# Eight experts ranked by load: four with 128 token columns in split precision, four with 64 in plain fp32

### Which function is being tuned?

```
logits = t @ router                      # 256 tokens, 8 experts
top_v, top_i = lax.top_k(logits, 2)
top_p = softmax(top_v)                   # two experts per token
for e in range(8):
    y = y + gate[:, e:e + 1] * ((silu(t @ w1[e]) * (t @ w3[e])) @ w2[e])
```

### Which lines change?

The experts are ranked by the number of their tokens, and eight places are run in a fixed order, wide and narrow in turn: the fullest expert, the fifth, the second, the sixth, and so on. The four fullest go to wide places, which work as before, with 128 token columns and split products. The four emptiest go to narrow places, with 64 columns: their weights are not split, and PE multiplies the raw fp32 pieces. The 64 columns use one half of the array's columns, so each product is made for two halves of the weight columns, one in each half of the array, with the results in partitions 0 to 63 and 64 to 127. The second run is made when an expert has more tokens than its place holds.

The ring in the expert stage has 10 slots where it had 7; the high buffers are 4 where they were 7. Which expert sits in which place is known when VectorE has ranked the counts (`places`); it writes the numbers to `place_i`, and SyncE reads them before it issues the first load of the stage. Before, the loads of the first expert were issued ahead of the router. The loops over the experts are written out.

```
-RING, RING_EXPERT = 5, 7
-HIGH_MIX, HIGH_DENSE, HIGH_EXPERT = 2, 4, 7
+RING, RING_EXPERT, RING_OVER = 5, 10, 7
+HIGH_MIX, HIGH_DENSE, HIGH_EXPERT, HIGH_OVER = 2, 4, 4, 3
...
+PLACE_RANK = [0, 4, 1, 5, 2, 6, 3, 7]
+WIDE = [True, False, True, False, True, False, True, False]
...
-        for n in range(RING * (rounds + 1), FIRST_EXPERT + RING):
+        for n in range(RING * (rounds + 1), FIRST_EXPERT):
...
         drained(sp, 1, "out1b")
+        sp.wait_ge(sem("placed"), 1)
+        for i in range(EXPERTS):
+            expert = sp.value_load(place_i[0:1, i:i + 1], min_val=0, max_val=EXPERTS - 1)
+            for j in range(EXP_PIECES):
+                n = FIRST_EXPERT + i * EXP_PIECES + j
+                load_placed(expert, j, n, n - RING_EXPERT if n >= FIRST_EXPERT + RING_EXPERT else None)
...
+                if wide:
+                    ins = mm(pb[4 + half][:, :], pickT[:, tsl(tt)], yexp[:, half * 512:half * 512 + 512], start=True, stop=True)
+                else:
+                    hs = slice(64 * half, 64 * half + 64)
+                    ins = mm(pb[4 + half][:, :], pickT[hs, tsl(tt)], yexp[hs, 0:512], start=True, stop=True)
...
+        def narrow_up(tag, first, k, g):
...
+                for kk in range(2):
+                    n = first + 4 * g + 2 * w + kk
+                    arrived(n)
+                    for c in range(4):
+                        for half in range(2):
+                            ins = smm(pb[b][64 * half:64 * half + 64, 256 * w:256 * w + 256], hsel[:, 4 * kk + c, :],
+                                      raw(n).rearrange("p (k n) -> p k n", n=512)[:, c, 256 * half:256 * half + 256],
+                                      kk == 0 and c == 0, kk == 1 and c == 3)
...
+        def narrow_down(tag, first, o):
...
+                    for half in range(2):
+                        ins = smm(pb[4][64 * half:64 * half + 64, :], actT[:, at, :],
+                                  raw(n).rearrange("p (k n) -> p k n", n=D)[:, k, half * 512:half * 512 + 512],
+                                  b == 0, b == EXP_BLOCKS - 1)
...
+        def hsel_whole(tag, k):
+            for b in range(2):
+                ve.wait_ge(sem(tag + "gathered"), k * 3 + (b + 1))
+                ins = tt_(hsel[:, 4 * b:4 * b + 4, :], pb[2 + b][:, 0:256].rearrange("p (a b) -> p a b", a=4),
+                          g_ffn[:, 4 * b:4 * b + 4].unsqueeze(2).broadcast_to([P, 4, 64]), ALU.mult)
```

### Where does the old version spend its time?

How to read it: one execution, slowest core, us unless ns; L and a number is a source line. 1 busy time by engine, 2 the same in 40 slices (tenths; PEclk the granted TensorE clock), 3 DMA queues, 4 the chain that set the end, 5 groups by cost and what they waited for, 6 DMA issues and landing times.

```text
span 1929.6 us, 26082 instructions
## 1 busy us (share of the span) xinstructions
PE 1854.0 (96%) x9836; PEld 1541.7 (80%) x9836; DVE 1414.5 (73%) x1400; ACT 1100.3 (57%) x1044; POOL 28.6 (1%) x17
## 2 busy tenths in 40 slices
PE   7999999899999999998999999999999999999997
PEld 6977676899879776866788887888878878888785
DVE  4765855555536567655889888898889888898886
ACT  4544413544435445134677676676776867677664
POOL 0000100000000001100000000000000000000000
PEclk9989999899989899998999999999999999999999
DMA  7423213455634233132989989899899898998984
GB/s 268 154 87 131 88 66 109 157 189 193 227 133 173 88 131 109 44 108 96 379 343 372 353 345 348 338 377 350 344 353 370 347 346 339 372 354 345 348 336 167
DMA packets 65218, 471.63 MB, mean 244 GB/s; under 512 B 7232, under 2 KB 7232, under 8 KB 8320
## 3 DMA queue, kind: packets, MB, share of 16 engines
q1 hardware_dynamic: 64784, 469.05, 64.2%
q0 software_dynamic: 368, 1.65, 0.2%
HBM read 469.62 MB, written 1.05 MB: 244 GB/s over the span
## 4 chain that ended last, share of the span: by engine, by line
PE 87%; DVE 8%; ACT 2%; issue 2%; DMA 1%; SPq 0%; DVEq 0%; ACTq 0%
PE bank L519 74%; DVE arena L1537 3%; PE bank L1112 2%; DVE ring_a_r L1537 1%; PE bank L1158 1%; PE bank L1150 1%; DVE xn L1537 1%; PE bank L879 1%; ACT high_a L1226 1%; DVE arena L1543 1%; PE bank L872 1%; PE bank L794 1%; PE bank L736 1%; DMA smalls<-small 1%; PE bank L738 0%
## 5 line engine op out<-in xcount | busy, mean ns | idle before, releaser
L1537 DVE TENSOR_TENSOR ring_a_r<-ring_a,high_a 128x2048 fp32r<-128x2048 f32 x178 | 404.1, 2287 | 161.6 <-ACT high_a L1226 161.5
L1226 ACT ACTIVATE high_a<-ring_a 128x2048 fp32r<-128x2048 f32 x178 | 337.4, 1914 | 133.2 <-PE bank L519 113.2
L1537 DVE TENSOR_TENSOR ring_a_r<-ring_a,high_expert 128x2048 fp32r<-128x2048 f32 x144 | 323.1, 2285 | 29.2 <-ACT high_expert L1226 29.2
L1226 ACT ACTIVATE high_expert<-ring_a 128x2048 fp32r<-128x2048 f32 x144 | 269.7, 1918 | 18.3 <-DMA ring_a<-stream 18.1
L519 PE MATMUL bank<-high_expert,hsel_h 128*128 128x512 f32 x640 | 256.8, 401 | 0.4 <-DVE ring_a_r L1537 0.4
L519 PE MATMUL bank<-high_expert,hsel_l 128*128 128x512 f32 x640 | 249.7, 390 | 0.0
L519 PE MATMUL bank<-ring_a_r,hsel_h 128*128 128x512 f32 x640 | 249.2, 389 | 0.0
L1537 DVE TENSOR_TENSOR ring_b_r<-ring_b,high_expert 128x2048 fp32r<-128x2048 f32 x96 | 216.1, 2285 | 8.3 <-ACT high_expert L1226 8.2
L1226 ACT ACTIVATE high_expert<-ring_b 128x2048 fp32r<-128x2048 f32 x96 | 180.2, 1912 | 17.9 <-DMA ring_b<-stream 17.9
L519 PE MATMUL bank<-hT_h,ring_a_r 128*128 128x256 f32 (+1 forms) x592 | 169.1, 286 | 0.0
L519 PE MATMUL bank<-high_a,hT_h 128*128 128x512 f32 (+1 forms) x416 | 164.9, 396 | 0.8 <-issue 0.8
(11 more groups left out here) (324 smaller groups left out, 3281.4 us busy)
## 6 DMA issues: line engine op xcount, KB each, us to landing
ring_a<-stream SPq DMA_DIRECT2D x347, 1024.0 KB, 4.8
ring_b<-stream SPq DMA_DIRECT2D x96, 1024.0 KB, 4.8
consts<-const SPq DMA_DIRECT2D x1, 1254.5 KB, 7.7
resid<-x SPq DMA_DIRECT2D x1, 1024.0 KB, 5.2
y<-xn SPq DMA_DIRECT2D x2, 512.0 KB, 2.6
smalls<-small SPq DMA_DIRECT2D x1, 824.5 KB, 11.2
smalls<-small POOLq DMA_DIRECT2D x1, 824.5 KB, 6.0
arena<-final_g POOLq DMA_DIRECT2D x1, 512.0 KB, 4.1
```

What stands on the lines that cost most here:

```text
L1226: a(high(n), raw(n), ACT.Copy).then_inc(sem("split_hi"), 1)
L1537: return v.tensor_tensor(o, i0, i1, op)
```

### How fast was the old version?

| | us |
|---|---|
| runs | 1927.82, 1929.12, 1932.63 |
| median of the runs | 1929.12 |
| profiled execution, its span | 1929.6 |
| PE busy with matmuls | 1854.0 (96%) |
| VectorE busy | 1414.5 (73%) |
| ScalarE busy | 1100.3 (57%) |
| GpSimd busy | 28.6 (1%) |
| moved by DMA | 471.63 MB, mean 244 GB/s |

### What happened to the run time?

The edit saved 6.2% of the run time.

The changed kernel takes **1809.1 us** (median of 4 runs, 1807.4 to 1811.6), the kernel before, timed beside it, 1928.5 us: a ratio of 0.9379, 95% interval 0.9366 to 0.9392. The profiled execution's span is 1805.6 us; the same execution counts 1807.4 us among the four runs, the lowest of them, since a run's time here is some 1.8 us above its span. The forecast was 1800 us, with a range of 1768 to 1850.

A forecast was written before the change was run, and what follows sets the result against it. It took PE's matmuls to bound the kernel, with transfers next. Start 917.3, first wide 121.4, narrow 88, three pairs of 221.4 and end 14.5 gave 1805; the DMA's count gave 1798; forecast 1800 us, range 1768 to 1850.

The forecast's parts named there:

- Narrow expert: Expert stage, narrow places: 0.107 us per 256-column instruction, 84.7 us of PE against 125.2, 88 us with the DMA's limit.
- Wide: Expert stage, wide places: PE keeps its work, 124 us each, plus 1.7 us for a clock drop after the gap.
- Narrow to wide: Start of each later wide place: PE idles 7.7 us for landing, ScalarE's split, VectorE's split and the token low halves.
- Start: Start of the expert stage: loads wait for the ranking, so the first matmul comes 4.8 us later, at 917.3.
- End: After the last matmul: 14.5 us instead of 15.8, as the narrow last expert copies 512 columns and scatters by halves.
- Four high buffers: Wide places: 4 high buffers instead of 7 cost nothing; 3 us per expert allowed if VectorE's slack breaks.
- DMA: Expert loads: 2.49 us a piece at 421 GB/s, 8.9 us lost per wide place at the full ring, 1798 us total.
- SyncE waits for PE only late in wide places: Sign expected in the changed kernel's profile: SyncE's load queue waits for PE's slots only late in wide experts.
- the one at 388 GB/s: Rival on expert loads: the full DMA rate doesn't hold, 2.70 us a piece, 1833 to 1838 us; chance 0.14.
- the one at 357: Rival on expert loads: they are at their limit already, about 357 GB/s, 1915 us; chance 0.03.
- The clock never fell inside a narrow expert: Answers a rival: PE's clock halves in narrow experts, about 165 us each, 2085 us in all; chance 0.06.
- The serial halves: Rival on narrow products: the two array halves run one after the other, 2053 us; chance 0.03.

The follow-up runs named there:

- the grouped order: The changed kernel with its four wide places first and its four narrow ones behind them: 1829.8 us, 0.9486 of the kernel before the change.
- the clock held: The changed kernel with seven unread products on PE ahead of each of the three later wide places: 1801.5 us, 0.9336 of the kernel before the change.
- the run without the wait for the ranks: The changed kernel with SyncE loading experts in a fixed order right for these inputs, without reading the ranks: 1808.8 us, 0.9368 of the kernel before.

### Why was the prediction right?

The time, 1809.1, lies 0.5% above the 1800 forecast, and the mechanism is the one put first: half of PE's work leaves four experts, then PE (wide) and the DMA (narrow) bind in turn, and the ring joins them. By its steps:

- **Narrow expert, 0.107 us per instruction, 84.7 us of PE, 88 us in all.** In the trace of the changed kernel eight instructions of the up part repeat every 0.863 us, 0.108 each, the down part when dense takes 1.717 us a piece (1.72 predicted), and a place takes 87.6 to 89.1 us. Right, and for the reason given: PE sets the pace until the pieces in hand are used up, then the DMA does. In the first narrow place PE waits only for the last eight pieces, from 1108.3 us on; the ring of 7 and the grouped order show the same.
- **Wide, 124 + 1.7 for the clock.** 125.5 to 126.6; with the clock held, 124.1. The clock's cost was taken from the first gather; it falls on the first matmuls, and is 2.05 us, not 1.7. The first wide place, put at 121.4 us, took 123.2, with 3.4 us at half clock; in the run without the wait for the ranks, where the clock stayed at 1.00 there, it took 121.8.
- **Narrow to wide, 7.7 us.** 6.83 to 6.91. The four steps were named in their order; PE's last piece ends 1.94 us after its start, not 1.72, and the eight token steps take 2.15 us, not 2.28.
- **Start, 4.8 us.** 5.3 by the ranks' time: index 3.0 us behind the ranks' copy (3.7 predicted), first load 1.2 us later (1), landing 4.7 us after that (4.8).
- **End, 14.5 us.** 15.0, from 1790.65.
- **Four high buffers at nothing.** 1839.3 with seven against 1837.7 with four, both in a ring of 7: shown.
- **DMA, 2.49 us a piece, 8.9 us lost per wide place, in all 1798.** The loss was mis-sized. The pieces come every 2.45 us at best, yet from the start of a later wide place to that of the narrow one behind it 46 pieces land (3 in hand at the start, 7 at the end) in 126.2 us (the mean of three), so 126.2 - 46 x 2.45 = 13.5 us are lost. The ring's lead was 7 and 3, where 8 and 3.8 were worked out. The price of a piece made up for some of it: 2.45 is the median in the changed kernel, and within the narrow places, where a few pieces take 2.5 to 3.8 us, the mean is 2.50 to 2.53, close to the 2.49. Taking 1800 between this count and the sum over PE's path (1805) moved the forecast away from the better of the two: the profiled execution has 1805.6. That this sum fits to within 1 us is in part luck: the start came 2.1 us sooner than its 917.3, as the ranks came sooner in this execution, and the first wide place took 1.8 us more.
- **SyncE waits for PE only late in wide places.** This sign did not come. SyncE waits at all 326 loads behind the first ten, in a narrow place too: for 65.6 of the 87.5 us from 1259.8 to 1347.3, while the DMA's share is 1.01. Loads issued there land some 15 us later, behind others in the queue, so a wait of SyncE for a slot does not show that the DMA stands idle.

Of the rivals, the one at 388 GB/s and the one at 357 fall with 426 GB/s over 800 us. The Trainium skill, DMA: Bandwidth & Descriptors, has both figures: some 358 GB/s as one core's share (Specifications) and 425 measured for one core alone with 16 MB (Bandwidth); the second agrees with this trace, and the sum that the first would have given, 1912, does not. The clock never fell inside a narrow expert (1.00 in all four). The serial halves did not happen, not even when written one after the other.

### What carries over to other kernels?

When one engine's work is cut until another limit is level with it, alternate the pieces that each limit binds and give the buffer between them the memory: the same eight places take 21 us more when grouped and 29 us more with three ring slots fewer, while the later start of the loads costs some 2 us in the profile and nothing that the runs can tell. Of a saving on the engine that binds, ask who takes over: one more narrow expert took 40 us from PE and 11 from the kernel. And count what a wait costs behind its end too: a gap of 7 us cost 2 us more through the clock.

### What did the runs show of the hardware?

- Matmuls on the two column halves of the array do not keep the program's order among each other: with eight instructions per half in a row, a later piece's products started on the free half while three of the earlier piece's on the other half still had to start, each half at 0.216 us per 256 columns. The Trainium skill, TensorE: Matmul & The Clock Gate (Part 3), says that matmuls start in strict program order; this trace differs.
- The DMA held 426 GB/s for 800 us in 1 MiB pieces, where the kernel before had shown 421 over 20 us.
- Fourteen matmul instructions without use, in 6.3 us of waiting, saved some 2 us each of three times, since the granted clock stayed at 1.00.
